# Local attention's values as the held operand, with the division before the product

### What does this kernel compute?

```python
scores = einsum(q, k) * HEAD_DIM ** -0.5 - slopes * dist         # masked outside the window of 128
probs = softmax(concatenate([scores, sink], axis=-1))[..., :-1]
out = einsum('bngrqk,bnkgd->bnqgrd', probs, v)                   # T = 256 queries, 64 values each
...
y_attn = windowed_gqa(q_a, k_a, v_a, sink_logits) @ w_o_attn
```

### What was edited?

The values `va` become the held operand (64 columns) and the turned probabilities of two heads stream through (512 columns). Even heads write partitions 0 to 63 and odd heads 64 to 127 of bank 6 + g, which is the layout that the output product reads, so the turning of the quotients goes. The division moves ahead of the turning: a new step `gqa_p` multiplies the 128x2048 probabilities by the reciprocals on VectorE. The product is moved out once per group (`gqa_out(g)`). The steps stand in other places, and ScalarE now has the same list as the others.

```diff
-          ("decay", 3), ("unit", 6), ("gqa_t", 0), ("unit", 7), ("gqa_s", 1), ("gqa_pv", 0), ("unit", 8), ("unit", 9),
-          ("gqa_t", 1), ("unit", 10), ("gqa_pv", 1), ("gqa_rows", 0), ("unit", 11), ("gqa_out", 0),
-          ("decay", 0), ("unit", 12), ("ret_s", 0), ("decay", 1), ("ret_s", 1), ("unit", 13), ("ret_pv", 0), ("ret_s", 2),
+          ("decay", 3), ("unit", 6), ("gqa_p", 0), ("unit", 7), ("gqa_t", 0), ("unit", 8), ("gqa_s", 1), ("gqa_pv", 0), ("gqa_out", 0),
+          ("unit", 9), ("unit", 10), ("gqa_p", 1), ("unit", 11), ("gqa_t", 1), ("unit", 12), ("gqa_pv", 1), ("gqa_out", 1),
+          ("decay", 0), ("ret_s", 0), ("decay", 1), ("ret_s", 1), ("unit", 13), ("ret_pv", 0), ("ret_s", 2),
...
-AT = ORDER2.index(("gqa_s", 1))
-ORDER2_ACT = ORDER2[:AT] + [("unit", 8), ("gqa_s", 1)] + [step for step in ORDER2[AT + 1:] if step != ("unit", 8)]
...
# ScalarE
-                    if n != 8:
-                        split_next(U + n)
+                    split_next(U + n)
...
-                def gqa_out(_):
-                    for b in range(2):
-                        act.wait_ge(ev("attn_turned"), 2 * l + b + 1)
-                        A_(mt_hi[:, 2 * b:2 * b + 2, :], ps[:, 2 + b, :].rearrange("p (k t) -> p k t", k=2), ACT.Copy).then_inc(ev("attn_hi"), 1)
+                def gqa_out(g):
+                    act.wait_ge(ev("g_product"), 2 * l + g + 1)
+                    A_(mt_hi[:, 2 * g:2 * g + 2, :], ps[:, 6 + g, :].rearrange("p (k t) -> p k t", k=2), ACT.Copy).then_inc(ev("attn_hi"), 1)
...
# VectorE
+                def gqa_p(g):
+
                     dve.wait_ge(ev("g_exp"), 2 * l + g + 1)
                     link(TTo(rec, rec, sums, ALU.add))
-                    link(nc.vector.reciprocal(rec_all[:, 8 * g:8 * g + 8], rec))
-
-                def gqa_rows(_):
-
-                    dve.wait_ge(ev("g_product"), 2 * l + 2)
...
+                    link(nc.vector.reciprocal(rec, rec))
+                    TTo(g_s, g_s, rec.rearrange("p (h t) -> p h t", t=TT).unsqueeze(3).to_broadcast([P, 4, TT, T]), ALU.mult).then_inc(ev("g_probs"), 1)
+
+                def gqa_out(g):
+                    low_of(mt_lo[:, 2 * g:2 * g + 2, :], mt_hi[:, 2 * g:2 * g + 2, :], 6 + g, ev("attn_hi"), 2 * l + g + 1, ev("attn_mt"))
...
# TensorE
                 def gqa_t(g):
-                    pe.wait_ge(ev("g_exp"), 2 * l + g + 1)
+                    pe.wait_ge(ev("g_probs"), 2 * l + g + 1)
...
                 def gqa_pv(g):
                     pe.wait_ge(ev("g_probsT"), 2 * l + g + 1)
-                    for i in range(4):
-                        h = 4 * g + i
-                        for t in range(TT):
-                            for k in range(2):
-                                last = MM(ps[:, 6 + t, h * 64:(h + 1) * 64], g_t[:, i, k, t * P:(t + 1) * P], va[:, k, g * 64:(g + 1) * 64],
-                                          start=k == 0, stop=k == 1)
+                    for k in range(2):
+                        for odd in range(2):
+                            r = slice(64 * odd, 64 * odd + 64)
+                            last = MM(ps[r, 6 + g, :], va[:, k, g * 64:(g + 1) * 64], g_t[:, odd:4:2, k, :], start=k == 0, stop=k == 1)
                     last.then_inc(ev("g_product"), 1)
-
-                def gqa_out(_):
-                    pe.wait_ge(ev("attn_rows"), l + 1)
-                    turn_four(attn, ev("attn_turned"))
```

More of the change, by code:

```diff
@@ L287, in two_blocks @@
         y_sq = [area(11008, 2 * TT, 4, 64), area(15616, 2 * TT, 4, 64)]
-        attn = area(12032, TT, 512)
         y_mix = area(9984, 2, TT, D)
@@ L303, in two_blocks @@
         d_mx, d_nm, d_sums, d_rec = [mx, tiny(732, 8)], [nm, tiny(740, 8)], [sums, tiny(748, 8)], [rec, tiny(756, 8)]
-        rec_all = tiny(388, 16)
         sink = tiny(404, 8)
@@ L956, in mixer @@
                 tasks = {"unit": unit, "decay": decays, "gqa_s": gqa_s, "gqa_t": gqa_t,
-                         "gqa_pv": lambda g: g or split_next(U + 8), "gqa_rows": nothing, "gqa_out": gqa_out, "ret_s": nothing, "ret_pv": nothing,
+                         "gqa_pv": nothing, "gqa_p": nothing, "gqa_out": gqa_out, "ret_s": nothing, "ret_pv": nothing,
                          "sigmoid": sigmoid, "ret_mean": ret_mean, "ret_norm": nothing, "ret_t": ret_t,
@@ L961, in mixer @@
                          "merge": merge, "out": out}
-                for name, n in ORDER2_ACT + END2_ACT:
+                for name, n in ORDER2 + END2_ACT:
                     tasks[name](n)
@@ L1479, in gqa_s @@
                     TTo(rec.rearrange("p (h t) -> p h t", t=TT), sk, mh, ALU.subtract).then_inc(ev("g_max"), 1)
+                def gqa_p(g):
                     dve.wait_ge(ev("g_exp"), 2 * l + g + 1)
                     link(TTo(rec, rec, sums, ALU.add))
-                    link(nc.vector.reciprocal(rec_all[:, 8 * g:8 * g + 8], rec))
-                def gqa_rows(_):
-                    dve.wait_ge(ev("g_product"), 2 * l + 2)
-                    r = rec_all.rearrange("p (h t) -> p h t", t=TT)
-                    for t in range(TT):
-                        last = TTo(attn[:, t, :].rearrange("p (h e) -> p h e", e=64), ps[:, 6 + t, :].rearrange("p (h e) -> p h e", e=64),
-                                   r[:, :, t].unsqueeze(2).to_broadcast([P, 8, 64]), ALU.mult)
-                    last.then_inc(ev("attn_rows"), 1)
-                def gqa_out(_):
-                    for b in range(2):
-                        low_of(mt_lo[:, 2 * b:2 * b + 2, :], mt_hi[:, 2 * b:2 * b + 2, :], 2 + b, ev("attn_hi"), 2 * l + b + 1, ev("attn_mt"))
+                    link(nc.vector.reciprocal(rec, rec))
+                    TTo(g_s, g_s, rec.rearrange("p (h t) -> p h t", t=TT).unsqueeze(3).to_broadcast([P, 4, TT, T]), ALU.mult).then_inc(ev("g_probs"), 1)
+                def gqa_out(g):
+                    low_of(mt_lo[:, 2 * g:2 * g + 2, :], mt_hi[:, 2 * g:2 * g + 2, :], 6 + g, ev("attn_hi"), 2 * l + g + 1, ev("attn_mt"))
                 def ret_s(h):
@@ L1588, in mixer @@
                 tasks = {"unit": unit, "decay": decays, "gqa_s": gqa_s, "gqa_t": nothing,
-                         "gqa_pv": nothing, "gqa_rows": gqa_rows, "gqa_out": gqa_out, "ret_s": ret_s, "ret_pv": nothing,
+                         "gqa_pv": nothing, "gqa_p": gqa_p, "gqa_out": gqa_out, "ret_s": ret_s, "ret_pv": nothing,
                          "sigmoid": nothing, "ret_mean": ret_mean, "ret_var": ret_var, "ret_norm": ret_norm, "ret_t": ret_t,
@@ L2350, in mixer @@
                 tasks = {"unit": unit, "decay": nothing, "gqa_s": gqa_s, "gqa_t": gqa_t, "gqa_pv": gqa_pv,
-                         "gqa_rows": nothing, "gqa_out": gqa_out, "ret_s": ret_s, "ret_pv": ret_pv, "sigmoid": nothing,
+                         "gqa_p": nothing, "gqa_out": nothing, "ret_s": ret_s, "ret_pv": ret_pv, "sigmoid": nothing,
                          "ret_mean": nothing, "ret_var": nothing, "ret_norm": nothing, "ret_t": ret_t,
```

### Where does the old version spend its time?

One profiled execution on the slowest core, in us unless ns is written; L12 is line 12 of the kernel. 1 busy time (PEld: TensorE's weight loads), 2 busy tenths in 40 slices (PEclk: granted clock), 3 DMA queues, 4 the chain that ended last, 5 costly groups with the idle time before them and its releaser, 6 DMA issues.

```text
span 1421.4 us, 20354 instructions
## 1 busy us (share of the span) xinstructions
PE 1372.1 (97%) x8145; PEld 1207.7 (85%) x8145; DVE 1014.8 (71%) x1019; ACT 780.8 (55%) x790; POOL 77.8 (5%) x93
## 2 busy tenths in 40 slices
PE   6998999999999999999999999999999999999996
PEld 6987999998988879999989878788888888888874
DVE  5887654567456796555574477888888888888887
ACT  4674444444555444444445544437777767767763
POOL 2000000001000000000000000038000000000000
PEclk9999999999999999999999999999999999999998
DMA  9544666674454456666744443479999999999991
GB/s 272 159 149 121 175 180 190 191 225 130 159 173 139 126 178 190 191 181 179 237 151 138 162 153 106 163 270 323 370 356 362 330 358 359 342 357 374 354 316 58
DMA packets 238851, 317.99 MB, mean 224 GB/s; under 512 B 10544, under 2 KB 141744, under 8 KB 238640
## 3 DMA queue, kind: packets, MB, share of 16 engines
q1 hardware_dynamic: 234048, 300.52, 64.1%
q0 software_dynamic: 4720, 16.32, 4.0%
HBM read 314.70 MB, written 2.10 MB: 223 GB/s over the span
## 4 chain that ended last, share of the span: by engine, by line
PE 82%; DVE 9%; ACT 5%; DMA 1%; issue 1%; POOL 0%; SPq 0%; DVEq 0%; ACTq 0%
PE ps L1808 25%; PE ps L1810 24%; PE ps L1809 24%; DVE w_lo L1080 2%; ACT w_hi L620 1%; PE ps L2208 1%; PE ps L2227 1%; PE ps L2455 1%; DMA lg_all<-in_decay_bwd_dram 1%; DVE w_lo L1662 1%; PE ps L1849 1%; PE ps L2394 1%; ACT scr L900 1%; DVE x L1116 1%; DMA raw<-in_w_in_dram 1%
## 5 line engine op out<-in xcount | busy, mean ns | idle before, releaser
L1080 DVE TENSOR_TENSOR w_lo<-raw,w_hi 128x2048 fp32r<-128x2048 f32 x126 | 287.9, 2290 | 177.3 <-ACT w_hi L620 151.3
L620 ACT ACTIVATE w_hi<-raw 128x2048 fp32r<-128x2048 f32 x99 | 188.6, 1908 | 115.4 <-PE ps L1810 112.9
L1808 PE MATMUL ps<-xt_hi,w_hi 128*128 128x256 f32 x848 | 240.2, 283 | 0.0
L1809 PE MATMUL ps<-xt_lo,w_hi 128*128 128x256 f32 x848 | 239.9, 283 | 0.0
L1810 PE MATMUL ps<-xt_hi,w_lo 128*128 128x256 f32 x848 | 239.9, 283 | 0.0
L1662 DVE TENSOR_TENSOR w_lo<-raw,w_hi 128x2048 fp32r<-128x2048 f32 (+1 forms) x65 | 143.6, 2216 | 29.0 <-ACT w_hi L984 28.9
L1808 PEld LDWEIGHTS ps<-xt_hi,w_hi 128*128 128x128 f32 x848 | 162.6, 192 | 1.5 <-issue 0.7
L1809 PEld LDWEIGHTS ps<-xt_lo,w_hi 128*128 128x128 f32 x848 | 162.7, 192 | 0.9
L1810 PEld LDWEIGHTS ps<-xt_hi,w_lo 128*128 128x128 f32 x848 | 162.7, 192 | 0.0
L1808 PE MATMUL ps<-w_hi,xt_hi 128*128 128x512 f32 (+2 forms) x448 | 160.6, 359 | 1.6 <-DVE scr L1454 1.5
L1810 PE MATMUL ps<-w_hi,xt_lo 128*128 128x512 f32 (+2 forms) x448 | 156.6, 350 | 0.0
(11 more groups left out here) (440 smaller groups left out, 2644.0 us busy)
## 6 DMA issues: line engine op xcount, KB each, us to landing
raw<-in_moe_w_dram SPq DMA_DIRECT2D x144, 512.0 KB, 5.7
raw<-in_w_in_dram SPq DMA_DIRECT2D x99, 512.0 KB, 4.8
scr<-in_moe_w_dram SPq DMA_DIRECT2D x90, 512.0 KB, 7.2
raw<-in_ffn_w_dram SPq DMA_DIRECT2D x66, 512.0 KB, 4.8
scr<-in_moe_w_dram SPq DMA_DIRECT2D x54, 384.0 KB, 5.3
raw<-in_w_gate_dram SPq DMA_DIRECT2D x22, 512.0 KB, 4.0
raw<-in_w_up_dram SPq DMA_DIRECT2D x22, 512.0 KB, 5.3
raw<-in_w_down_dram SPq DMA_DIRECT2D x22, 512.0 KB, 4.4
```

Of the source, the lines that this page charges most:

```text
L620: A_(w_hi[:, slot, :], raw[:, slot, :], ACT.Copy).then_inc(hi_ready, 1)
L1080: TTo(w_lo[:, slot, :], raw[:, slot, :], w_hi[:, slot, :].bitcast(F32), ALU.subtract).then_inc(lo_ready, 1)
L1808: MM(dst, a_hi, b_hi, start=start, stop=False)
L1809: MM(dst, a_hi, b_lo, start=False, stop=False)
```

### What were the times without the change?

| | |
|---|---|
| median of 3 runs | 1423.04 us (1421.91 to 1423.48) |
| span of the profiled execution | 1421.4 us |
| TensorE (PE) busy | 1372.1 us, 97% |
| VectorE (DVE) busy | 1014.8 us, 71% |
| ScalarE (ACT) busy | 780.8 us, 55% |
| 380 to 402 us: PE, DVE, ACT busy | 21.44, 14.00, 13.89 us |
| 402 to 424 us: PE, DVE, ACT busy | 22.00, 9.40, 14.89 us |
| 436 to 486 us: PE, DVE, ACT busy | 50.00, 35.48, 20.20 us |
| PE waiting for ACT before the scores, 364 to 436 us | 1.1 and 0.6 us |
| ACT on the exponentials of one group | 16 instructions, 381.5 to 385.6 us |
| granted TensorE clock, 364 to 486 us | 1.00 |

### Did it help?

Slower: a run takes 1.9% more time than it did.

| | before | after |
|---|---|---|
| median | 1422.99 us (4 runs, 1421.91 to 1423.48) | 1450.15 us (4 runs, 1448.08 to 1452.19) |
| ratio of the times | | 1.0189, 95% interval 1.0177 to 1.0202 |
| span of the profiled execution | 1421.4 us | 1446.2 us |
| TensorE busy, by the first part of the page | 1372.1 us, 97% | 1374.9 us, 95% |
| layer 0: start of the first scores to start of the first retention product | 68.45 us | 80.79 us |

The kernel is 1.9% slower. The two attention stretches are longer by 12.3 and 13.8 us, 26.2 together, in profiled executions that differ by 24.8. Between them, from the first retention product of layer 0 to the first scores of layer 1, 319.7 us became 319.8; ahead of them it is 0.5 us more, and behind them 592.7 us became 590.8. So the loss lies where the change acts.

The account below looks back on a forecast made before the run. TensorE was taken to bound the mixer. Unit 13 starting near 444.8 instead of 434.95 meant 9.9 us more per layer, saving included; twice that on 1423 gave 1442 us, range 1430 to 1454.

Parts of the forecast that it names:

- The saving: TensorE's attention work per layer: two four-head products from 3.6 to 1.8 us each, dropped turns 0.9; 4.5 us saved.
- The first wait: TensorE, done with unit 7 by about 392.9, idles before the first turning until the divided probabilities come near 397.0: 4 us.
- The second wait: TensorE, free at 419.4, waits for the bank that ScalarE frees at 423.1 after exponentials, split and table load: 3.7 us.
- The third wait: TensorE waits for the second group's division, ready at 430.5: 1.8 us.
- The fourth wait: Before unit 13, the retention scores wait for the low half of the attention output until 442.7: 3 us.
- The other side: ScalarE and VectorE keep ahead, waits hide behind matmuls, 4.5 us per layer saved in full: 1414 us; faster 0.12.

### Why was the prediction right, and the step that it lacked?

The forecast was 1442 us, with 1430 to 1454 as its range, against 1423.04 before; 1450.15 was measured, with a ratio of 1.0189 (1.0177 to 1.0202). Direction and range held, the size was 8 us short.

**The main cause of the measured outcome.** The change makes TensorE, which bounded the kernel, stand idle for 12.0 us per layer in front of its steps where it stood 1.3, and then run at half clock for part of the time behind each of the three long idle stretches, which took another 5.2 us of work in the first layer and 6.8 in the second; the cheaper product and the dropped turning give back only 4.15 us per layer. With these stretches filled by idle products, so that the clock stayed up, the changed kernel took 1442.06 us; with the steps back in their old order it took 1436.51; with the multiplication of the probabilities left out 1439.82; with both edits 1420.35. So both the multiplication ahead of the turning and the new places of the steps make the waits, and the clock adds some 8 us.

**The saving** was put at 4.5 us per layer: the product from 3.6 us to 1.8, twice, and the turning of the quotients 0.9. Measured: 1.87 us per product and 0.8 for the turning, 4.15. The estimate for the product came from one in the program's first block, with weights of 64 columns in alternate halves too, where instructions of 128 columns start 56 ns apart. Here 8 instructions of 512 columns started within 1.87 us, 234 ns each or 58 per 128 columns, while the turnings, with all 128 columns held, start 108 ns apart for 128 columns. That difference suggests that the two column halves run together. The Trainium skill's page "TensorE: Matmul & The Clock Gate", section "Measured speedup vs the span model", gives 2.38 times for three narrow (32-column) products in separate column groups; no run here has the two halves one after the other, to set a factor beside it.

**The first wait,** for the division, was forecast at 4 us with the probabilities ready near 397.0; it was 3.8, with the first turning at 397.4. The reading behind it, that VectorE comes to the multiplication only when it has split two units, is what the trace shows: the exponentials end at 386.2, the multiplication starts at 395.1. With the multiplication left out the wait was 1.4 us.

**The second wait,** for the bank that ScalarE must empty, was forecast at 3.7 us and measured 3.7. It came from the order, as argued: ScalarE stood 7.75 us in the step of the exponentials, ahead of the step that frees the bank. With the multiplication left out it was still 3.7 us, and in the old order it was gone.

**The third wait** was forecast at 1.8 us, for the second division, and did not appear: the projection unit ahead of the second turning ran at a low clock and ended so late that the division was done. With the clock kept up it came back, as 1.47 us.

**The fourth wait,** of the retention scores for the low half of the attention output, was forecast at 3 us and measured 3.2.

**The step that was missing** is the speed of TensorE behind a wait. The forecast reckoned 9.9 us per layer, with all steps at the speed they had before. Measured were 12.3 and 13.8 us. In the first layer the granted clock fell to means of 0.74 to 0.76 for 7 us behind each of the three long idle stretches, 5.2 us of work, part of which hid the third wait; in the second it was 6.8 us. The run with filled stretches, at a clock of 1.00, took 1442.06 us, the number that had been forecast for the change itself. That they agree so closely is in part luck: its two stretches were longer by 8.9 us each, not 9.9.

**The sum.** The four waits and the saving that the forecast names make 12.5 - 4.5 = 8.0 us per layer. The other 1.9 stand only in its points of time: they hold short waits before the seventh projection unit, measured at 0.46 and 0.88 us, and one of 0.75 us that was there before; the rest has no term.

**The other side,** 1414 us, had the waits hide behind the matmuls. With the old order and the multiplication left out, 1420.35 us was reached; of the changed kernels that do the whole computation, the one in the old order was the fastest, at 1436.51.

**A second miss, in the experiments:** the new arithmetic in the old order was expected at 1422 us. Its waits at the turnings were nearly as reckoned, 4.7 us for 4.4, but behind waits of 2.05 and of 1.2 us the clock came down, to means of 0.80 and 0.78 over 8 us. Of its 12.6 us, 8.9 lie in the attention; 2.5 stand ahead of it in the profiled execution, in work that the change doesn't touch, and their cause stays open.

**A third miss:** with the old order and the multiplication left out, 1415 us was expected and 1420.35 measured. The attention gave back 3.2 us per layer instead of 4.5, as 0.7 us of waits were left, and a fall of the clock in the retention behind it cost another 3.2 us.

### What carries over to other kernels?

An operation that moves from behind a product to in front of it, or to another engine, is priced by what that engine has queued ahead of it: here 2.3 us of multiplication stood behind two splits, and TensorE idled 3.8 us, 1.4 of them even with the multiplication left out. When several engines walk one list of steps, follow each engine through the new list with the old durations; a step that frees a bank must not stand behind one that waits for a third engine. And where TensorE bounds the time, allow for a slower clock behind every new idle stretch: here three stretches of 3.2 to 3.8 us per layer, six in all, cost some 8 us more than their own length.

### What did the runs show of the hardware?

The length of an idle stretch alone does not tell whether the clock falls. With the new arithmetic in the old order of steps, the clock was 1.00 in the 6 us behind a wait of 2.65 us, and fell behind one of 2.05 us. In both kernels in the old order TensorE waits 0.27 us, does 8 short products and waits 1.23 us; behind this the mean clock was 0.78 with the multiplication and 1.00 without it:

```profile
429.00:432.00 3.00, 1.56 (x10) 0.85 (x8) 2.46 (x4) 3.00 (x5) 0.00 (x0) 1.00 0.88 266
432.00:440.00 8.00, 7.95 (x40) 6.59 (x40) 6.20 (x12) 3.43 (x6) 0.54 (x1) 1.00 0.60 197
```

Nor does it need a wait. In the kernel in the old order without the multiplication, the clock was 1.00 from 440 to 474 us with TensorE busy all that time and then fell to a mean of 0.57 for 8 us; with the idle stretches filled, the mean was 1.00 from 479 to 487 us and 0.76 in the next 7, again with TensorE busy throughout. Both times it was among the small products of the retention, which other runs did at 1.00. What else decides it was not tried.

It also moves the time without any change of the waits: in the changed kernel layer 1 has the same three long waits as layer 0, and its stretch took 1.5 us longer, with 6.8 us of work lost to the clock against 5.2.
